# A new order of loads, column groups and banks at both ends of a hybrid decoder layer, and attention values turned by a DMA within SBUF

## What was changed

Group numbers of a strip are reordered, and a list `PRO` says in which order the first 31 groups run, nine of them of the second strip, before the loop; each of 29 loop steps then takes five groups. The first weight piece holds only the columns of the memory queries; the pieces are issued as the first x tiles and squares come in, the memory weights near the end, `wout` last. x of the second strip is loaded before `mem` and turned on TensorE. The bias of the spatial mixing is made from column sums (two matmuls in place of eight) and a per-partition scale. The attention values of a tile are turned by a DMA from `ybc` into `ycT`, in SyncE's queue. After the last groups, output projections use four banks in turn. VectorE, ScalarE, GpSimd and SyncE follow the new order.

```diff
...
-G_STEP = (0, 6, 11, 16, 22)
-G_MQ, G_Q, G_K, G_SV = 0, 2, 5, 7
-G_V = (4, 6, 11, 12)
-G_U = (8, 9, 10, 13)
+G_MQ, G_Q, G_K, G_SV = 0, 2, 4, 6
+G_V = (5, 7, 9, 11)
+G_U = (8, 10, 12, 13)
 G_Z = (18, 19, 20, 21, 14, 15, 16, 17)
-T_DMA = 6
-PIECES = [(512, 1152), (2176, 2688), (2688, 2816), (0, 512), (1664, 2176), (1152, 1664)]
+PRO = ([(0, j) for j in (0, 1, 2, 3, 4, 5, 7, 9, 11, 6)] + [(1, j) for j in range(5)] + [(0, j) for j in (8, 10, 12, 13)]
+       + [(0, j) for j in range(14, 22)] + [(1, j) for j in range(5, 9)])
+PRE, PER = 31, 5
+LAST = 27
+PIECES = [(896, 1152), (512, 896), (2176, 2688), (2688, 2816), (0, 512), (1664, 2176), (1152, 1664)]
+FIRST = (0, 2, 5, 6, 8, 14, 18)
+T_DMA = 8
+def step_groups(k):
+    return [divmod(PRE + PER * (k + 1) + i, GPS) for i in range(PER)]
...
+    def out_bank(n, half):
+        return bk[B_D] if n <= LAST else bk[(B_PJ, B_PJ + 1, B_PJ + 2, B_D)[(2 * (n - LAST - 1) + half) % 4]]
...
+        def transpose_y(n):
+            q.wait_ge(v_pvs, n + 1)
+            q.wait_ge(v_pvm, n + 1)
+            if n >= 2:
+                q.wait_ge(v_ctr, n - 1)
+            q.dma_start(out=ycT[n % 2][:], in_=ybc[n % 2][:], transpose=True).then_inc(d_ycT[n % 2], 16)
...
+        q.dma_start(out=ident_f, in_=ident_d).then_inc(d_ident, 16)
+        for n in range(4):
             load_x(n)
-        q.dma_start(out=tO[:], in_=x_d[3 * P:4 * P, :]).then_inc(d_x3, 16)
-        q.dma_start(out=ident_f, in_=ident_d).then_inc(d_ident, 16)
         q.dma_start(out=gpre[:], in_=gpre_d).then_inc(d_gpre, 16)
+        q.wait_ge(d_win[2], 16)
+        for n in range(4, 8):
+            load_x(n)
         q.dma_start(out=gmem[:], in_=gmem_d).then_inc(d_gmem, 16)
-        load_mem(0)
-        load_mem(1)
-        q.dma_start(out=vgcol[:], in_=vgcol_d).then_inc(d_vgcol, 16)
-        q.dma_start(out=esink[:], in_=sinks_d).then_inc(d_sinks, 16)
-        q.dma_start(out=EBT[:], in_=ebias_d).then_inc(d_ebias, 16)
-        q.dma_start(out=gpost[:], in_=gpost_d).then_inc(d_gpost, 16)
+        for i in range(4):
+            load(8 + i, mem_d[i * P:(i + 1) * P, :])
...
+        for k in range(-1, NT + 1):
+            if k >= 1:
+                store(k - 1)
+            n = step_tile(k)
+            if n is not None and n + 1 < NT:
+                load_x(n + 1)
+            if k + 1 < NT:
+                transpose_y(k + 1)
+                load_residual(k + 1)
+            if k == 0:
+                q.dma_start(out=gpost[:], in_=gpost_d).then_inc(d_gpost, 16)
+            if n is not None:
+                transpose_x(n)
...
-        def y_transposes(n):
-            q.wait_ge(v_pvs, n + 1)
-            q.wait_ge(v_pvm, n + 1)
-            v = bk[B_S1][:, 0:256].bitcast(BF16).rearrange("p (k c) -> p k c", k=4)
-            for c in range(4):
-                r = q.transpose(out=v[:, c, :], in_=ybc[n % 2][:, c * P:(c + 1) * P], identity=ident_bf[:])
-            r.then_inc(p_ctr, 1)
...
+            if n <= LAST:
+                if i:
+                    q.wait_ge(v_o, i)
+                else:
+                    q.wait_ge(v_bias, 1)
+            elif i < 2 * (LAST + 1) + 3:
+                q.wait_ge(a_pj, NS * GPS)
             else:
-                q.wait_ge(v_bias, 1)
+                q.wait_ge(v_o, i - 3)
+            o = out_bank(n, half)
...
+        for ja in range(4):
+            transposes(ja)
+        for j in range(5):
             project(0, j)
+        for t in range(4):
+            project(0, G_V[t])
+            if t:
+                transposes(3 + t)
+        project(0, G_SV)
+        transposes(7)
+        for j in range(5):
+            project(1, j)
+        for j in G_U:
+            project(0, j)
+        for i in range(4):
+            project(0, G_Z[4 + i])
+            transposes(8 + i)
         mem_kv(0)
         mem_kv(1)
+        for j in G_Z[0:4]:
             project(0, j)
+        window_logits(0)
+        project(1, 5)
+        mem_logits(0, 0)
+        project(1, 6)
+        mem_logits(0, 1)
+        project(1, 7)
+        spatial_bias()
+        project(1, 8)
+        for k in range(-1, LAST + 1):
+            g, n = step_groups(k), k + 1
+            window_logits(k + 2)
+            project(*g[0])
+            spatial(n)
+            if k < 0:
+                mem_logits(0, 2)
+            project(*g[1])
+            if k < 0:
+                mem_logits(0, 3)
+            elif k % 4:
+                mem_logits(k // 4 + 1, k % 4)
+            if k >= 0:
+                out_project(k, 0)
+            window_values(n)
+            project(*g[2])
+            mem_values(n)
+            project(*g[3])
+            if k >= 0 and k % 4 == 0:
+                mem_logits(k // 4 + 1, 0)
+            project(*g[4])
+            if k >= 0:
+                out_project(k, 1)
+        window_logits(30)
+        for k in range(LAST + 1, NT):
+            n, has_n = k + 1, k + 1 < NT
             if has_n:
                 spatial(n)
+            if k == LAST + 1:
+                window_logits(31)
+            out_project(k, 0)
             if has_n:
                 window_values(n)
+            out_project(k, 1)
             if has_n:
                 mem_values(n)
...
-                q.wait_ge(p_ctr, n - 1)
+                q.wait_ge(d_ycT[n % 2], 16 * (n // 2))
...
-            q.wait_ge(p_ctr, n + 1)
-            q.wait_ge(a_pj, s * GPS + G_Z[7] + 1)
+            q.wait_ge(d_ycT[n % 2], 16 * (n // 2 + 1))
+            q.wait_ge(a_pj, pos(s, G_Z[7]) + 1)
             if n >= 3:
                 q.wait_ge(p_out, 2 * (n - 2))
-            v = bk[B_S1][:, 0:256].bitcast(BF16).rearrange("p (k c) -> p k c", k=4)
-            q.tensor_tensor(out=yT[n % 3][:, 4:8, :], in0=v, in1=sz47[s % 2][:, :, t * P:(t + 1) * P],
+            q.tensor_tensor(out=yT[n % 3][:, 4:8, :], in0=ycT[n % 2][:], in1=sz47[s % 2][:, :, t * P:(t + 1) * P],
                             op=ALU.mult).then_inc(v_ctr, 1)
...
+        for k in range(-1, LAST + 1):
+            g, n, xn = step_groups(k), k + 1, step_tile(k)
+            spatial_out(n)
+            window_bias(k + 2, 0)
+            window_bias(k + 2, 1)
+            gate_z_of(last)
+            for i in v_tiles(last):
+                stats(i)
+            window_out(n)
+            mem_out(n)
+            if k >= 0:
+                out_scale(k, 0)
+            if xn is not None:
+                normalise_x(xn)
+            for i in v_tiles(last):
+                vhat_out(i)
+            for i in v_tiles(g[0:3]):
+                stats(i)
+            gate_z_of(g[0:3])
+            y_out(n)
+            for i in v_tiles(g[0:3]):
+                vhat_out(i)
+            if k >= 0:
+                out_scale(k, 1)
+                finish(k)
+            last = g[3:5]
+        gate_z_of(last)
+        window_bias(30, 0)
+        window_bias(30, 1)
+        for k in range(LAST + 1, NT):
+            n, has_n = k + 1, k + 1 < NT
             if has_n:
                 spatial_out(n)
                 window_out(n)
                 mem_out(n)
+            if k == LAST + 1:
+                window_bias(31, 0)
+                window_bias(31, 1)
+            out_scale(k, 0)
+            out_scale(k, 1)
             if has_n:
                 y_out(n)
+            finish(k)
...
+        q.wait_ge(d_xa[0], 16)
         load_win(0)
         load_win(1)
+        for ja in range(4):
+            rms(ja)
         load_win(2)
         load_win(3)
         for i in range(3):
             q.memset(Vaug[i][:], 1.0)
         q.memset(mvaug[0][:], 1.0)
         q.memset(mvaug[1][:], 1.0).then_inc(g_ms, 1)
+        q.memset(ones_f, 1.0).then_inc(g_ones, 1)
+        for n in range(4):
+            rms(4 + n)
+            if n == 1:
+                load_win(4)
+                load_win(5)
+            rstd(n)
+        q.dma_start(out=wmem_bf[:], in_=wmem_v).then_inc(d_wmem, 16)
+        load_win(6)
+        for ja in range(8, 12):
             rms(ja)
+        load_wout(0)
+        load_wout(1)
...
```

More of the change, by code:

```diff
@@ L96, in build_program @@
     vgcol = sb("vgcol", [P, 4])
+    vbcol = sb("vbcol", [P, 4])
     wsT_bf = sb("wsT_bf", [P, 512], BF16)
@@ L151, in build_program @@
     d_tr = [sem(f"d_tr{i}") for i in range(2)]
+    d_ycT = [sem(f"d_ycT{i}") for i in range(2)]
     d_gpreb = sem("d_gpreb")
@@ L154, in build_program @@
     d_out = [sem(f"d_out{i}") for i in range(2)]
-    d_win = [sem(f"d_win{j}") for j in range(6)]
+    d_win = [sem(f"d_win{j}") for j in range(7)]
     d_wout = [sem(f"d_wout{h}") for h in range(2)]
@@ L191, in sync, with load @@
     def sync(q):
-        def load_x(n):
[L193 to L203, removed]
+        def load(ja, src):
+            tile, done, _ = xa_tile(ja)
+            if ja >= 4:
+                q.wait_ge(v_xs, (ja - 3 if ja >= 7 else ja - 4) + 1)
+            q.dma_start(out=tile[:], in_=src).then_inc(done, 16)
@@ L223, in sync @@
-        for n in range(4, 7):
-            load_x(n)
```

(279 more changed lines are left out.)

275 lines of the change are left out of this document (96 added, 179 removed).

## The computation

```python
h = rms_norm(x, pre_norm_g)                       # x (16, 2048, 1024), fp32
a_u, a_v, sq, sk, sv, mq, z = split(h @ w_in)     # 512, 512, 256, 128, 128, 256, 1024 columns
# A: per chunk of 128 positions and group of 128 channels
v = layer_norm(gelu(a_v)) * v_g + v_b
y_a = gelu(a_u) * (tril(w_s) @ v + b_s)
# B: 4 query heads on 2 key heads of 64, window 128, bias by distance, a sink in the softmax
y_b = sliding_window_attention(sq, sk, sv, sinks, rel_bias)
# C: 4 heads of 64 into 256 memory tokens
mk, mv = split(rms_norm(mem, mem_norm_g) @ w_mem_kv)
y_c = softmax(mq @ mk.T / 8) @ mv
y = concat(y_a, y_b, y_c) * silu(z)
out = x + rms_norm(y @ w_out, post_norm_g)
```

## The kernel as it stood

| what | value |
|---|---|
| time, median of 3 runs | 587.23 us (586.03 to 589.46) |
| profiled execution | 588.27 us, span 586.7 us on the slowest core |
| TensorE busy | 514.9 us (88%) |
| VectorE busy | 353.0 us (60%) |
| ScalarE busy | 338.8 us (58%) |
| GpSimd busy | 166.5 us (28%) |
| first wait of TensorE's chain at the start | memory weights, 8% of the span |

### Its profile

The page is one execution under the profiler, slowest core; times in us unless marked ns, Lnnn a source line. Parts: engine busy times, 40 slices in busy tenths (PEclk is TensorE's granted clock), DMA queues, the critical chain, the costliest instruction groups (busy, mean ns, idle before and its releaser), DMA issues.

```text
span 586.7 us, 11719 instructions; the slowest of 8 cores (578.9 to 586.7 us)
## 1 busy us (share of the span) xinstructions
PE 514.9 (88%) x3220; PEld 249.4 (43%) x3220; DVE 353.0 (60%) x984; ACT 338.8 (58%) x580; POOL 166.5 (28%) x284
## 2 busy tenths in 40 slices
PE   0664958899999999999999999999999999996663
PEld 0323533345444544454445444544454445442220
DVE  0512532746775687668765786588657865774442
ACT  2312226757776776677667775777677756663110
POOL 6302200222423232323232333233323332323220
PEclk9987868999999999999999999999999999998766
DMA  8999991433544244434443444344444321121221
GB/s 193 209 238 215 201 166 21 109 95 111 130 137 130 104 138 134 126 108 130 135 126 115 127 128 131 120 127 127 127 126 125 93 90 73 58 89 72 73 72 72
DMA packets 53153, 71.88 MB, mean 123 GB/s; under 512 B 30945, under 2 KB 39265, under 8 KB 53090
## 3 DMA queue, kind: packets, MB, share of 16 engines
q1 hardware_dynamic: 43730, 62.22, 34.9%
q0 software_dynamic: 9360, 8.91, 11.2%
HBM read 56.44 MB, written 16.78 MB: 125 GB/s over the span
## 4 chain that ended last, share of the span: by engine, by line
PE 80%; DMA 9%; DVE 4%; issue 3%; ACT 2%; POOL 1%; DVEq 0%; ACTq 0%; POOLq 0%; SPq 0%
PE bk L271 37%; PE bk L431 21%; PE bk L278 8%; DMA sb_wmem_bf<-wmem 8%; PE bk L287 2%; PE bk L364 2%; PE bk L416 1%; PE bk L407 1%; PE bk L376 1%; DVE sb_tO L785 1%; PE bk L353 1%; PE bk L324 1%; PE bk L330 1%; DVE sb_vhat L711 1%; DVE sb_hT L669 1%
## 5 line engine op out<-in xcount | busy, mean ns | idle before, releaser
L271 PE MATMUL bk<-sb_hT,sb_win_bf 128*128 128x512 bf16 x1088 | 258.5, 382 | 4.4 <-DVE sb_hT L669 1.6
L271 PEld LDWEIGHTS bk<-sb_hT,sb_win_bf 128*128 128x128 bf16 x1088 | 100.0, 98 | 112.5 <-issue 12.7
L431 PE MATMUL bk<-sb_wout_bf,sb_yT 128*128 128x512 bf16 x512 | 131.8, 404 | 10.7 <-DVE sb_tO L785 7.4
L785 DVE TENSOR_TENSOR sb_tO<-bk,sb_gpost 128x512 f32<-128x512 f32 x64 | 43.9, 687 | 68.0 <-ACT sb_junk L600 67.9
L431 PEld LDWEIGHTS bk<-sb_wout_bf,sb_yT 128*128 128x128 bf16 x512 | 49.8, 102 | 78.4 <-issue 30.5
L600 ACT ACTIVATE sb_junk<-bk 128x512 bf16<-128x512 f32 x64 | 38.2, 597 | 67.1 <-PE bk L431 67.0
L278 PE MATMUL bk<-sb_win_bf,sb_hT 128*128 128x512 bf16 x256 | 63.0, 391 | 3.4 <-DMA sb_win_bf<-win 3.4
L913 POOL TENSOR_TENSOR sb_yT<-sb_tA,sb_gu 128x512 bf16<-128x512 f32 x32 | 51.2, 1599 | 47.2 <-DVE sb_tA L730 38.0
L510 ACT ACTIVATE sb_xs<-sb_xa 128x1024 bf16<-128x1024 f32 x35 | 36.9, 1056 | 22.9 <-DMA sb_xa<-mem 12.2
L791 DVE SCALAR_TENSOR_TENSOR sb_xd<-sb_tO,sb_r,sb_xd 128x1024 f32<-128x1024 f32 x32 | 41.0, 1281 | 13.3 <-POOL sb_r L926 11.7
L921 POOL TENSOR_SCALAR sb_r<-sb_ss 128x1 f32<-128x1 f32 x32 | 10.0, 313 | 131.3 <-ACT sb_junk L600 131.3
(11 more groups left out here) (85 smaller groups left out, 606.0 us busy)
## 6 DMA issues: line engine op xcount, KB each, us to landing
sb_xd<-x SPq DMA_DIRECT2D x32, 512.0 KB, 3.3
out<-sb_xd SPq DMA_DIRECT2D x32, 512.0 KB, 2.8
sb_xa<-x SPq DMA_DIRECT2D x31, 512.0 KB, 4.1
sb_win_bf<-win POOLq DMA_DIRECT2D x4, 1024.0 KB, 57.3
sb_xa<-mem SPq DMA_DIRECT2D x4, 512.0 KB, 15.8
sb_wout_bf<-wout POOLq DMA_DIRECT2D x2, 1024.0 KB, 38.4
sb_win_bf<-win POOLq DMA_DIRECT2D x1, 1280.0 KB, 20.6
sb_wmem_bf<-wmem POOLq DMA_DIRECT2D x1, 1024.0 KB, 47.7
```

The costliest lines, as they stand in the source:

```text
L271: r = q.matmul(out=o[:], lhsT=win_bf[:, k, col:col + P], rhs=hT[s % 2][:, k, :], start=(k == 0), stop=(k == 7))
L431: r = q.matmul(out=bk[B_D][:], lhsT=yT[n % 3][:, k, :], rhs=wout_bf[:, k, half * 512:(half + 1) * 512], start=(k == 0), stop=(k == 7))
L785: q.tensor_tensor(out=tO[:, hs], in0=bk[B_D][:], in1=gpost[:, hs], op=ALU.mult).then_inc(v_o, 1)
```

## Forecast, written ahead of the run

TensorE was taken to bound every step between about 118 and 532 us. First output projection at 117 us, 369 us of loop (to 486) and 50 us of tail make 536; 4 us for stalls give 540 us, range 524 to 560.

## Timing with the edit

New time over old: 1.0827, so slower.

| | before | changed |
|---|---|---|
| time, median | 588.35 us | 636.43 us (635.63 to 650.79) |
| ratio, 95% interval | 1 | 1.0827 (1.0773 to 1.0881) |
| span of the slowest core | 586.7 us | 633.8 us |
| start: to tile 0's first output projection | 121.6 us | 153.5 us |
| loop: from there to tile 27's second half | 406.7 us | 427.1 us |

The account below looks back on a forecast made before the run.

Parts of the forecast that it names:

- The start: Before the first output projection: 38 column groups are done by then, and it comes at 117 us, against 121.8 before.
- The 91 us of work: Start: 72 us for 38 column groups, plus some 19 us for memory keys, turns, logits and bias.
- the allowance of 10 us for late pieces and a low clock: Start: 10 us added to the first turn at about 16 us and the work, giving 117 us.
- The loop: Middle: a step falls from 14.7 to 13.4 us, and 27.5 steps take 369 us, ending at 486 us.
- 4 us for new stalls: Loop: 4 us added to the sum of 536 us for new stalls, giving 540 us.
- The DMA in place of TensorE's turns: Loop: lasts about 3.1 us, hides behind some 9 us of other TensorE work, and saves turns of 0.39 us per tile.
- the prediction's rival: Loop: VectorE waits in order for DMA-turned values behind 512 KB loads; 2.2 us lost per step, about 600 us; slower 0.04.
- the term: Loop: turns of attention values no longer on TensorE, 0.39 us saved per tile.
- The tail: After the loop's last output projection: four tiles at 4 to 7 us, three gaps, 8 us for the end; 50 us taken.
- the 4 allowed: Loop: the 4 us added to the sum for new stalls.

## Afterwards

### Why the prediction was wrong

It said 540 us (range 524 to 560), 8% faster; the changed kernel took 636.4 us, 8.3% slower. The main cause is the new order of the work, at two places where engines wait for each other in program order: a start in which TensorE, ScalarE, GpSimd and VectorE take turns over single tiles, and value groups of a strip (those whose result VectorE has to normalise) set so close that VectorE's chain cannot follow. With copies in place of the turning DMAs the changed kernel took 630.4 us, the kernel before 585.8. Spreading the value groups alone brought the 630.4 down to 611.7. Taking the squares of mem ahead, loading `gpost` early and loading the second strip's x early, all three at once, brought 585.7, which is the time before the change; the x load moved nothing, and 21 of these 26 us are the start. The work itself was summed nearly right. Against the kernel before, the span grew by 47 us: 40 us more of TensorE's idle time (71.8 to 111.4) and 7.5 us more of its busy time.

**The start, predicted to reach the first output projection at 117 us.** It came at 153.5 us. That the memory weights would no longer hold TensorE was right. The 91 us of work were right too: TensorE was busy for 103.5 us at a mean granted clock of 0.89, which makes 92 us at the full clock (an estimate). The failed step is the allowance of 10 us for late pieces and a low clock. The low clock alone took some 11 us, and from the first turn on TensorE was idle for 37 us more. It was not the weights that came late: 28 of the 37 us are waits for normalised tiles, 17 of them for mem. ScalarE takes the square of a mem tile after it has emptied a group, GpSimd makes the scale, VectorE the normalised tile, TensorE turns it, and only then projects the next group; so a turn and a group together took about 8 us, four times. With the squares taken ahead of these groups, the last of the turns ended 22 us earlier and the first output projection came at 130.3 us, not at 151.4.

**The loop, predicted at 369 us.** It took 427. The pace of an undisturbed step was nearly right, 13.65 us against 13.4, and 27.5 such steps are 375 us. The failed step is that the shorter step was taken for every step, with 4 us for new stalls. TensorE was idle for 36 us: 5.3 for `gpost`, 10.7 for x tiles whose turning DMA came late (7.8 of them for the third strip's first steps), and the other 20 nearly all beside value groups. Some 16 us more went to the lower clock (390.9 us busy at 0.96; an estimate). Four value groups stood in seven consecutive groups. VectorE's chain for one of them (statistics 1.2 us, a wait of 1.5 us for GpSimd, normalisation 1.3 us) stands in order with the x tile, the attention output and the scaling of the output projection. Mean VectorE load (278 of 427 us) hid this. Beside the value groups of each of the last six strips, ScalarE waited 2.8 to 5.6 us for a gate buffer, and in four of the six a half step took 9.3 to 11.6 us in place of 6.2 to 7.9. Steps with three value groups were not the worst: the two longest stalls came with two, and which neighbour in VectorE's or GpSimd's order weighs most was not tested. Spread over thirteen groups, with the same work, the loop fell from 425.2 to 405.9 us. A third buffer for the gelu's output gave 6.4 us only and moved the stalls to other half steps, so it was VectorE's chain in program order and not the number of buffers.

**The DMA in place of TensorE's turns, predicted to hide behind 9 us of work and to save 0.39 us per tile.** It landed in 2.5 us, as foreseen. In the kernel before, as a plain copy, and with x copied too, it took 585.8 us against 588.7, so it is not what makes the kernel slow. In the new order turning on TensorE was 13.1 us faster than a copy by DMA. By the profiled executions 4.6 us of this are in the tail and 9 in the loop's first step, where TensorE waited 6.5 us because `gpost` was late: its load stands in SyncE's queue behind the wait for the attention values. That is the form in which the prediction's rival (in-order waits for the DMA-turned values, 600 us) came true in part; what stood behind the DMA, more than the DMA, was late. The rest was not taken apart. The saving was half of the term: the half step with turns takes 7.62 us and without 7.40, so 0.22 us, since the busy times of short matmuls overlap: four turns count 0.39 us as busy and take 0.22 of TensorE's time. By the Trainium skill ("TensorE: Matmul & The Clock Gate", section "Wait — 56ns, not 53.3ns?") matmuls of 128 and 512 columns start 55.6 and 215.7 ns apart at the full clock; the traces agree, with 0.22 us for four turns and 1.73 us for eight matmuls of 512.

**The tail, predicted at 50 us.** It took 53.3 us, 5.1 less than before. Right: two halves together, then a gap of 4.5 to 5.2 us for the DMA and VectorE. With the turns on TensorE it took 45.8, against 50.4 with plain copies.

**What stays open.** Even with the value groups spread, the squares taken ahead and `gpost` loaded early the kernel is 46 us above the prediction: 13 at the start, 33 in the loop, 3 in the tail, less the 4 allowed. 8.4 us of the loop is TensorE's wait for the x of the third strip, which is turned in the very step that needs it; 7 us is the pace of a step. The remaining waits were not tested. What the squares and `gpost` are worth one by one was read from the trace and not timed. All these kernels were timed with copies that land some 0.5 us earlier than turning DMAs; the changed kernel itself is 6 us slower than with copies, and the kernel before with a turning DMA for the attention values was not timed.

### What to carry to other kernels

When work is shifted so that a busy engine does less per step, check the step with the heaviest mix on every other engine, in program order, and not the mean load: at 65% busy VectorE's chain held up about one step in five. Where a producer and a consumer are interleaved one by one, put the producer's work at least one item ahead on every engine of the chain. A new wait in a shared DMA queue delays all loads behind it, so loads that are needed once go ahead of it.

### What the runs showed of the hardware

- A stall costs twice. After a wait of 5.3 us the output projection ran for 3.57 us in place of 1.89, at a granted clock of 0.50 (1.2 GHz), and after one of 7.8 us two groups took 5.93 us in place of 3.6, at a mean of 0.61. In the loop 36 us of idle time came with a mean granted clock of 0.96.
- With all eight cores dense in matmuls, the granted clock was 1.00 from 120 to 510 us in the kernel before.
- A turning DMA within SBUF of 128 x 512 bf16 landed in 2.5 us and a plain copy of the same in 2.0; SyncE spent 1.2 us on issuing the one and 0.5 on the other.
